# The first half of each RMSNorm moved into the matmul pass ahead of it, in a decoder layer on eight cores

## The chip, the cores and the metric

The kernel runs on all 8 cores of one Trainium2 chip, one batch element per core, with no communication between them. The metric is the device time in microseconds of the slowest core. Each core has TensorE (PE in the profile, with PEld for its weight loads), VectorE (DVE), ScalarE (ACT), GpSimd (POOL, which here only issues the weight DMAs) and SyncE (SP, which issues the loads of x and the stores of the output).

## The reference

One decoder layer on x (8 x 4096 x 1024, float32). Each of the four steps normalises x first, and adds its result to x; a last RMSNorm ends the layer.

```python
x = x + 0.5 * swiglu(rmsnorm(x, ffn1_norm), ffn1_w1, ffn1_w3, ffn1_w2)   # d_ff = 2816
x = x + hybrid_mixer(rmsnorm(x, mix_norm), ...)     # gated linear attention + causal pooling, merged by gates
x = x + cross_attention(rmsnorm(x, xa_norm), rmsnorm(mem, mem_norm), ...)  # 4 heads, 256 memory tokens
x = x + 0.5 * swiglu(rmsnorm(x, ffn2_norm), ffn2_w1, ffn2_w3, ffn2_w2)
out = rmsnorm(x, final_norm)

rmsnorm(x, g) = x * rsqrt(mean(x * x, axis=-1) + 1e-6) * g
swiglu(h, w1, w3, w2) = (silu(h @ w1) * (h @ w3)) @ w2
```

## The kernel before, in words

A core works through its 4096 tokens in four tiles of T = 1024, each taken through the whole layer. x lies transposed in SBUF for the length of a tile: `xT` (1024 channels as 8 chunks of 128 partitions, 1024 tokens, float32). A tile has two halves of SUB = 512 tokens, called chunk 0 and chunk 1 of a norm and s = 0 and s = 1 of a matmul pass; a matmul streams 512 tokens into one PSUM bank.

The order of the work is written out by hand. The program is recorded by a small scheduler (`Sched`): each engine gets its instructions in the order in which the code records them, and a wait is put in front of an instruction for each buffer that it reads or writes and that another engine has still to finish. Nothing is reordered. A matmul group records its matmuls at L106, a group of transposes at L122, every DMA at L134, so these three lines stand for most of the kernel in the profile.

One norm of one chunk is three pieces (`norm_pieces`): `p_sq` squares the chunk on ACT in two instructions (L349); `p_ones` sums over channels with 8 matmuls against a matrix of ones; `p_rest` takes Ln (L361) and Exp (L363) on ACT and then writes the normalised chunk with 8 DVE instructions (L369), into `hT` (bf16), or into `xT` itself for the final norm. `rmsnorm_T` runs chunk 0 whole, and of the last chunk only `p_sq`; `p_ones` and `p_rest` of it are deferred (`run_deferred`) into the matmuls of the next stage: after 3 groups in `proj_multi`, after 4 groups in `ffn`, after the second block in `store_tile`. The outputs of the mixer and of the cross attention have a hook already (`tail_hook`) that runs chunk 0 of the norm after them inside their s = 1 groups.

Stages of a tile: `load_tile` (64 float32 transposes of x into PSUM, ACT copies one half of each 128-token block to `xT` at L562, DVE the other at L565), `ffn(0)`, `mixer`, `xattn`, `ffn(1)`, `store_tile` (final norm, 64 transposes, copies into two staging buffers at L587 and L590, eight stores).

`ffn(l)` has two passes. The first (p1) takes 22 column groups of w1 and w3; for each, 8 + 8 matmuls, a Silu on ACT (L475) and a product on DVE (L478) into `gated`. The second (p2) is the down projection: for each of 8 output chunks m it loads one weight slab of w2 (22 x 128 columns, 704 KB), runs a group of 22 matmuls for s = 0 and one for s = 1, and adds each result into `xT` on DVE (L491).

Weights go through a ring of NSLOT = 5 slots, `slot0` to `slot4`. `wload` takes the next slot in turn and issues its DMA on the POOL queue. This waits until the slot's last reader is done, and everything behind it on that queue waits with it. `wpre` issues a load ahead of its use: `mix_q` and `mix_k` are issued in the mixer's first lines, ahead of its norm, and `ffn_pre` does the same for w1 and w3.

Of the kernel before, what the change touches and what calls it, by code (L numbers as in the profile page):

```python
# [8 lines left out]
ALU = mybir.AluOpType  # L9
# [3 lines left out]
T = 1024  # L13
SUB = 512
NSUB = T // SUB
DFF = 2816
NJ = DFF // 128
# [3 lines left out]
NSLOT = 5  # L21
SLOT_ELEMS = 4096

O_G_FFN1, O_G_MIX, O_G_XA, O_G_MEM, O_G_FFN2, O_G_FIN = 0, 8, 16, 24, 32, 40
# [143 lines left out]
def build_program(nt=SEQ // T, stage=99):  # L168
    nc = bass.Bass("TRN2", target_bir_lowering=False)
    S = Sched(nc)  # L170
# [29 lines left out]
    xT = sb("xT", [128, 8, T], F32)  # L200
# [40 lines left out]
    gated, gated_b = ov("gated", 0, [128, NJ, T], BF16, nb=NJ * NSUB)  # L241
# [42 lines left out]
    def psum():  # L284
        i = bank_rr[0] % 8
        bank_rr[0] += 1
        return banks[i], bank_b[i]
# [4 lines left out]
    xT_b = [[Buf(f"xT{m}_{s}") for s in range(NSUB)] for m in range(8)]  # L292
# [7 lines left out]
    slot_rr = [0]  # L300

    pre_issued = {}

    def wload(parts, key=None):
        if key is not None and key in pre_issued:
            return pre_issued.pop(key)
        i = slot_rr[0] % NSLOT
        slot_rr[0] += 1
        st = slots[i]
        S.dma("pool", [(vf(st), src) for (vf, src) in parts], [], [slot_b[i]], f"dma:slot{i}")  # L310
        return st, slot_b[i]

    def wpre(key, parts):
        pre_issued[key] = wload(parts)

    def v3(st, a, b):
        return st[:, 0:a * b].rearrange("p (a b) -> p a b", a=a)
# [66 lines left out]
    def rmsnorm_T(src3, src_bufs_fn, ntok, goff, dst3, dst_bufs_fn, chunks=None, defer_last=False):  # L384
        nch = (ntok + SUB - 1) // SUB
        cl = list(range(nch) if chunks is None else chunks)
        for c in cl:
            pcs = norm_pieces(src3, src_bufs_fn, ntok, goff, dst3, dst_bufs_fn, c)
            if defer_last and c == cl[-1]:
                pcs[0]()  # L390
                deferred.append(pcs[1])
                deferred.append(pcs[2])
            else:
                for p in pcs:
                    p()
# [7 lines left out]
    hdst = lambda lo, hi: hT[:, :, lo:hi]  # L403
    hdb = lambda c: [hT_b[c][0]] * 4 + [hT_b[c][1]] * 4

    def norm_x_to_h(goff, chunks=None):
        S.label = S.label.split("/")[0] + "/norm"
        rmsnorm_T(xsrc, xbufs, T, goff, hdst, hdb, chunks=chunks, defer_last=True)
# [44 lines left out]
        for jp in range(2):  # L453
            wpre(("ffn", l, jp), ffn_parts(l, jp))

    def ffn(l):
        w1v, w3v, w2v = kview(w1_d[l]), kview(w3_d[l]), kview(w2_d[l])
        S.label = f"ffn{l}/p1"
        pairs = [(0, 1), (2, 3), (4, 5), (6, 7), (8, 9), (10,)]
        for pair in pairs:  # L460
            loaded = [wload(ffn_parts(l, jp), key=("ffn", l, jp)) for jp in pair]
            for s in range(NSUB):
                for jp, (st, sbuf) in zip(pair, loaded):
                    sv = v3(st, 8, 512)
                    for jj in range(2):
                        j = jp * 2 + jj
                        rhs = lambda kc, s=s: hT[:, kc, s * SUB:(s + 1) * SUB]
                        b1, bb1 = psum()
                        S.mm([(b1[:], sv[:, kc, jj * 128:(jj + 1) * 128], rhs(kc), kc == 0, kc == 7) for kc in range(8)],
                             [sbuf] + hT_b[s], [bb1])  # L470
                        b3, bb3 = psum()
                        S.mm([(b3[:], sv[:, kc, 256 + jj * 128:256 + (jj + 1) * 128], rhs(kc), kc == 0, kc == 7)
                              for kc in range(8)], [sbuf] + hT_b[s], [bb3])
                        slt, slb = sl_t[(j * NSUB + s) % 2]
                        S.op("act", lambda e, b1=b1, slt=slt: e.activation(out=slt[:], in_=b1[:], func=AF.Silu),  # L475
                             [bb1], [slb[0]])
                        gb = gated_b[j * NSUB + s]
                        S.op("dve", lambda e, b3=b3, slt=slt, j=j, s=s: e.tensor_tensor(  # L478
                            out=gated[:, j, s * SUB:(s + 1) * SUB], in0=b3[:], in1=slt[:], op=ALU.mult),
                            [bb3, slb[0]], [gb])  # L480
                        if s == 0 and j == 1:
                            run_deferred()
        S.label = f"ffn{l}/p2"
        for m in range(8):
            st, sbuf = wload([(lambda st: v3(st, NJ, 128), w2v[:, :, m * 128:(m + 1) * 128])])
            sv = v3(st, NJ, 128)
            for s in range(NSUB):
                bk, bb = psum()
                S.mm([(bk[:], sv[:, j, :], gated[:, j, s * SUB:(s + 1) * SUB], j == 0, j == NJ - 1)
                      for j in range(NJ)], [sbuf] + [gated_b[j * NSUB + s] for j in range(NJ)], [bb])  # L490
                S.op("dve", lambda e, bk=bk, m=m, s=s: e.scalar_tensor_tensor(  # L491
                    out=xT[:, m, s * SUB:(s + 1) * SUB], in0=bk[:], scalar=0.5, in1=xT[:, m, s * SUB:(s + 1) * SUB],
                    op0=ALU.mult, op1=ALU.add), [bb], [xT_b[m][s]])

    def proj_parts(wv_cols, nchunk, kch):
        return [(lambda st: v3(st, kch, nchunk * 128), wv_cols)]
# [55 lines left out]

    def load_tile(t):
        S.label = "load"
        for blk in range(T // 128):
            src_t, src_b = xpf[blk]
            s = (blk * 128) // SUB
            for half in range(2):
                bk, bb = psum()
                S.tr([(bk[:, i * 128:(i + 1) * 128], src_t[:, (half * 4 + i) * 128:(half * 4 + i + 1) * 128], identF)  # L560
                      for i in range(4)], [src_b[0]] + CB, [bb])
                fn = lambda e, bk=bk, half=half, blk=blk: e.activation(  # L562
                    out=xT[:, half * 4:half * 4 + 4, blk * 128:(blk + 1) * 128],
                    in_=bk[:].rearrange("p (a b) -> p a b", a=4), func=AF.Copy)
                fn2 = lambda e, bk=bk, half=half, blk=blk: e.tensor_copy(  # L565
                    out=xT[:, half * 4:half * 4 + 4, blk * 128:(blk + 1) * 128],
                    in_=bk[:].rearrange("p (a b) -> p a b", a=4))
                wb = [xT_b[half * 4 + i][s] for i in range(4)]
                if half == 0:
                    S.op("act", fn, [bb], wb)  # L570
                else:
                    S.op("dve", fn2, [bb], wb)

    def store_tile(t, final_norm=True):
        S.label = "store"
        if final_norm:
            rmsnorm_T(xsrc, xbufs, T, O_G_FIN, xsrc, xbufs, defer_last=True)
        for blk in range(T // 128):
            r0 = t * T + blk * 128
            si = blk % 2  # L580
            s = (blk * 128) // SUB
            for half in range(2):
                bk, bb = psum()
                S.tr([(bk[:, i * 128:(i + 1) * 128], xT[:, half * 4 + i, blk * 128:(blk + 1) * 128], identF)
                      for i in range(4)], [xT_b[half * 4 + i][s] for i in range(4)] + CB, [bb])
                if half == 0:
                    S.op("act", lambda e, bk=bk, si=si: e.activation(out=stg[si][:, 0:512], in_=bk[:], func=AF.Copy),  # L587
                         [bb], [stg_b[si]])
                else:
                    S.op("dve", lambda e, bk=bk, si=si: e.tensor_copy(out=stg[si][:, 512:1024], in_=bk[:]),  # L590
                         [bb], [stg_b[si]])
            S.dma("sp", [(out_d[r0:r0 + 128, :], stg[si][:])], [stg_b[si]], [], f"dma:out{si}")
            if blk == 1:
                run_deferred()
# [23 lines left out]
    def mixer(t):  # L618
# [1 line left out]
        winv = kview(win_d)  # L620
        wpre("mix_q", proj_parts(winv[:, :, 0:512], 4, 8))
        wpre("mix_k", proj_parts(winv[:, :, 512:1024], 4, 8))
        norm_x_to_h(O_G_MIX)
        S.label = "mix/proj1"
        def ev_qk(si, m, s, bk, bb):
            if si == 0:
# [6 lines left out]
        st, sbuf = wload([(lambda st: v3(st, 8, 16), winv[:, :, 3072:3088])])  # L633
        sv = v3(st, 8, 16)
        S.op("dve", lambda e: e.memset(aT[:], 1.0), [], [aT_b[0]])
        for s in range(NSUB):
            bk, bb = psum()
# [3 lines left out]
        for nh in range(2):  # L641
            st, sbuf = wload([(lambda st: v3(st, 8, 512), winv[:, :, 1024 + nh * 512:1024 + (nh + 1) * 512])])
            sv = v3(st, 8, 512)
# [319 lines left out]
    for t in range(nt):  # L963
        load_tile(t)
        if stage >= 1:
            S.label = "ffn0"
            ffn_pre(0)
            norm_x_to_h(O_G_FFN1)
            ffn(0)
        if stage >= 2:  # L970
            mixer(t)
        if stage >= 3:
            xattn()
        if t + 1 < nt:
            prefetch_tile(t + 1)
        if stage >= 4:
            S.label = "ffn1"
            norm_x_to_h(O_G_FFN2, chunks=(1,))
            ffn(1)
        store_tile(t, final_norm=(stage >= 5))  # L980
    fin = []
    for key in ("dma:out0", "dma:out1"):
# [55 lines left out]
```

How the kernel before makes its waits and increments, by code:

```python
                def body(e, prog=prog, own=own):  # L153
                    for item in prog:
                        if item[0] == "wait":
                            e.wait_ge(self.semh[item[1]], item[2])
                        elif item[0] == "ins":
                            ins = item[1](e)
                            if item[2]:
                                ins.then_inc(own, 1)
                        else:
                            ins = item[1](e)
                            ins.then_inc(self.semh[item[2]], 16)
```

## Time and profile before

| | us |
|---|---|
| time of the runs, median of 2 (3869.55 to 3870.26) | 3869.91 |
| the profiled execution's own time | 3892.22 |
| its span on the slowest core (core 3) | 3890.7 |
| spans of the eight cores | 3861.0 to 3890.7 |
| PE busy | 3468.4 (89%) |
| DVE busy | 1382.7 (36%) |
| ACT busy | 913.1 (23%) |

The rows of the trace below are of core 3, the slowest core of that one execution. Times inside it are counted from the span's start; the 1.5 us between span and time lie around it.

### The profile page before, as it was taken

To read this page: it belongs to the slowest core of one execution; us is meant where nothing else is said; L and a number is where in the kernel's file an instruction comes from. 1 tells how busy PE (TensorE), PEld (TensorE's weight loads), DVE (VectorE), ACT (ScalarE), POOL (GpSimd) and SP (SyncE) were. 2 spreads that over 40 slices of the span, in tenths; PEclk is the share of its full clock that TensorE was granted. 3 is DMA by queue.
4 is the path that set the end of the run, shared out by engine and by line. 5 is a ranking of instruction groups with operands and counts; after the bars stand their busy time and mean duration, and the time that the engine had idled before them with its cause. 6 is when DMAs were issued, how large, how long until landed. Compare 5 with 4: busy or idle time off the path is not lost.

```text
span 3890.7 us, 43423 instructions; the slowest of 8 cores (3861.0 to 3890.7 us)
## 1 busy us (share of the span) xinstructions
PE 3468.4 (89%) x16248; PEld 1621.8 (42%) x16248; DVE 1382.7 (36%) x1852; ACT 913.1 (23%) x1317; POOL 320.5 (8%) x338
## 2 busy tenths in 40 slices
PE   4999889899699979989969996989997999798997
PEld 2443444344344344434434434434443434443443
DVE  2212355621321253561142126464123212746312
ACT  2111432210310243121031024222113113412211
POOL 1010000011011000001101100000110110000110
PEclk8899889999899979999989997999998999699998
DMA  9465526457457523636736651373682776054562
GB/s 156 51 61 65 69 29 118 50 66 71 87 65 71 75 34 51 116 36 75 80 67 76 68 75 22 56 119 45 72 95 55 73 74 76 2 70 61 66 66 59
DMA packets 465787, 265.02 MB, mean 68 GB/s; under 512 B 192800, under 2 KB 454960, under 8 KB 465584
## 3 DMA queue, kind: packets, MB, share of 16 engines
q0 software_dynamic: 455936, 227.19, 50.8%
q1 hardware_dynamic: 9648, 35.06, 2.6%
q8 instruction: 135, 2.21, 0.2%
q14 instruction: 68, 0.56, 0.0%
HBM read 472.61 MB, written 16.78 MB: 126 GB/s over the span
## 4 chain that ended last, share of the span: by engine, by line
PE 78%; DVE 13%; ACT 4%; issue 3%; DMA 1%; DVEq 0%; SPq 0%; ACTq 0%
PE psum_all L106 77%; DVE sb_hT L369 3%; DVE ov_rz L942 2%; DVE sb_xT L369 1%; PE psum_all L122 1%; DVE ov_onT L784 1%; DVE sb_Sbf L761 1%; DVE sb_S L760 1%; ACT ov_sq L349 1%; ACT L361 1%; DMA ov_stg<-mem 1%; DVE sb_S L763 1%; ACT ov_rstd L363 1%; DVE ov_xo L948 1%; DMA out<-ov_stg 1%
## 5 line engine op out<-in xcount | busy, mean ns | idle before, releaser
L106 PE MATMUL psum_all<-sb_hT,sb_slot 128*128 128x512 bf16 (+1 forms) x8512 | 1909.6, 388 | 105.7 <-DVE sb_hT L369 98.7
L106 PEld LDWEIGHTS psum_all<-sb_hT,sb_slot 128*128 128x128 bf16 (+1 forms) x8512 | 845.7, 100 | 1165.4 <-issue 249.0
L106 PE MATMUL psum_all<-ov_gated,sb_slot 128*128 128x512 bf16 x2816 | 609.1, 379 | 0.0
L478 DVE TENSOR_TENSOR ov_gated<-psum_all,ov_sl 128x512 bf16<-128x512 f32 x352 | 243.4, 691 | 979.3 <-PE psum_all L106 946.5
L475 ACT ACTIVATE ov_sl<-psum_all 128x512 bf16<-128x512 f32 x352 | 210.2, 597 | 989.1 <-PE psum_all L106 941.6
L106 PEld LDWEIGHTS psum_all<-ov_gated,sb_slot 128*128 128x128 bf16 x2816 | 275.4, 98 | 332.3
L134 POOL DMA_DIRECT2D sb_slot<-ffn_w x240 | 239.7, 1002 | 2109.4 <-PE psum_all L106 2107.0
L349 ACT ACTIVATE ov_sq<-sb_xT 128x2048 bf16<-128x2048 f32 x80 | 148.1, 1899 | 980.3 <-DVE sb_xT L491 584.3
L491 DVE SCALAR_TENSOR_TENSOR sb_xT<-psum_all,sb_xT 128x512 f32<-128x512 f32 x128 | 88.6, 692 | 518.7 <-PE psum_all L106 518.7
L369 DVE SCALAR_TENSOR_TENSOR sb_hT<-sb_xT,sb_small,ov_rstd 128x512 bf16<-128x512 f32 x256 | 189.5, 751 | 183.1 <-ACT ov_rstd L363 162.6
L106 PE MATMUL psum_all<-ov_xo,sb_slot 128*128 128x512 bf16 x512 | 119.2, 396 | 15.8 <-DVE ov_xo L948 15.8
L106 PE MATMUL psum_all<-ov_ogT,sb_slot 128*128 128x512 bf16 x512 | 121.0, 379 | 0.0
L106 PE MATMUL psum_all<-ov_smka,ov_vtok 128*128 128x128 bf16 x256 | 49.7, 282 | 71.4 <-DVE ov_onT L784 69.2
L942 DVE RECIPROCAL ov_rz<-psum_all 128x512 f32<-128x512 f32 x32 | 107.2, 3349 | 14.2 <-PE psum_all L106 14.2
L106 PE MATMUL psum_all<-ov_tga,sb_slot 128*128 128x512 bf16 x512 | 111.8, 379 | 0.0
L106 PE MATMUL psum_all<-sb_slot,sb_hT 128*128 128x512 bf16 x512 | 111.2, 379 | 0.0
L106 PE MATMUL psum_all<-ov_sq,sb_onesD 128*128 128x512 bf16 (+1 forms) x328 | 87.3, 415 | 26.7 <-ACT ov_sq L349 25.8
L122 PE MATMUL psum_all<-sb_small,sb_xT 128*128 128x128 f32 x256 | 47.1, 357 | 60.4 <-DVE sb_xT L369 60.4
L883 DVE SCALAR_TENSOR_TENSOR ov_t<-ov_tga,psum_all 128x512 f32<-128x512 bf16 x64 | 44.0, 688 | 151.9 <-ACT ov_zT L862 141.4
L134 POOL DMA_DIRECT2D sb_slot<-w_in x48 | 41.9, 874 | 555.9 <-PE psum_all L106 555.9
L106 PEld LDWEIGHTS psum_all<-ov_xo,sb_slot 128*128 128x128 bf16 x512 | 51.5, 101 | 83.2 <-issue 28.0
L106 PEld LDWEIGHTS psum_all<-ov_tga,sb_slot 128*128 128x128 bf16 x512 | 50.1, 98 | 60.4
(124 smaller groups left out, 2178.8 us busy)
## 6 DMA issues: line engine op xcount, KB each, us to landing
sb_slot<-ffn_w POOLq DMA_DIRECT2D x176, 512.0 KB, 10.8
sb_slot<-ffn_w POOLq DMA_DIRECT2D x64, 704.0 KB, 10.0
sb_slot<-w_in POOLq DMA_DIRECT2D x44, 1024.0 KB, 11.3
ov_xpf<-x SPq DMA_DIRECT2D x32, 512.0 KB, 12.7
out<-ov_stg SPq DMA_DIRECT2D x32, 512.0 KB, 2.8
sb_slot<-w_up_a POOLq DMA_DIRECT2D x8, 1024.0 KB, 11.1
sb_slot<-w_mix_out POOLq DMA_DIRECT2D x8, 1024.0 KB, 14.7
sb_slot<-xa_wq POOLq DMA_DIRECT2D x8, 1024.0 KB, 24.1
```

Source lines behind the costliest of these rows:

```text
L106: ("ins", (lambda e, o=o, l=l, r=r, st=st, sp=sp: e.matmul(o, l, r, start=st, stop=sp)), i == n - 1)
L122: self.prog[eng].append(("ins", (lambda e, o=o, a=a, idn=idn: e.transpose(o, a, idn)), i == n - 1))
L134: self.prog[queue].append(("dma", (lambda e, o=o, i=i: e.dma_start(out=o, in_=i)), key))
L349: S.op("act", lambda e, hf=hf: e.activation(out=sq[:, hf * 4:hf * 4 + 4, 0:w], in_=src3(lo, hi)[:, hf * 4:hf * 4 + 4, :], func=AF.Square), ...
L361: S.op("act", lambda e: e.activation(out=lnv[:, 0:w], in_=bk[:, 0:w], func=AF.Ln, bias=EPS), [bb], [lnv_b[0]])
L363: S.op("act", lambda e: e.activation(out=rstd[:, 0:w], in_=lnv[:, 0:w], func=AF.Exp, scale=-0.5), [lnv_b[0]], [rstd_b[0]])
L369: S.op("dve", lambda e, kc=kc: e.scalar_tensor_tensor(out=dst3(lo, hi)[:, kc, :], in0=src3(lo, hi)[:, kc, :], scalar=gvec(goff, kc), in1=r ...
L475: S.op("act", lambda e, b1=b1, slt=slt: e.activation(out=slt[:], in_=b1[:], func=AF.Silu), [bb1], [slb[0]])
L478: S.op("dve", lambda e, b3=b3, slt=slt, j=j, s=s: e.tensor_tensor(out=gated[:, j, s * SUB:(s + 1) * SUB], in0=b3[:], in1=slt[:], op=ALU.mult),
L491: S.op("dve", lambda e, bk=bk, m=m, s=s: e.scalar_tensor_tensor(out=xT[:, m, s * SUB:(s + 1) * SUB], in0=bk[:], scalar=0.5, in1=xT[:, m, s ...
L883: S.op("dve", lambda e, ba=ba, m=m, s=s: e.scalar_tensor_tensor(out=t1[:], in0=tga[:, m, sl(s)], scalar=1.0, in1=ba[:], op0=ALU.add, op1=A ...
L942: S.op("dve", lambda e, bz=bz, rz=rz: e.reciprocal(out=rz[:], in_=bz[:]), [bzb], [rz_b[0]])
```

## The change

`ffn` gets an argument `next_pcs`, the three pieces of chunk 0 of the norm that follows. Its second pass no longer takes s = 0 and s = 1 of one m together: it runs s = 0 for m = 0 to 7, with the eight loads; then records `p_sq` of the next norm; then runs s = 1 for m = 7 down to 0. The slabs of m = 3 to 7 are still in the five slots; those of m = 2, 1 and 0 are loaded a second time, into the slots of m = 7, 6 and 5 as these come free. `p_ones` and `p_rest` are recorded after the second group of the s = 1 pass. `mixer` and `store_tile` then norm chunk 1 only. `load_tile` records `p_sq` of the first norm's chunk 0 ahead of block 4 and the other two pieces ahead of block 6, and the norm ahead of `ffn(0)` does chunk 1 only.

```diff
-    def wload(parts, key=None):
+    def wload(parts, key=None, slot=None):
...
-        i = slot_rr[0] % NSLOT
-        slot_rr[0] += 1
+        if slot is None:
+            i = slot_rr[0] % NSLOT
+            slot_rr[0] += 1
+        else:
+            i = slot
...
-    def ffn(l):
+    def ffn(l, next_pcs=None):
...
+        held = {}
         for m in range(8):
-            st, sbuf = wload([(lambda st: v3(st, NJ, 128), w2v[:, :, m * 128:(m + 1) * 128])])
-            sv = v3(st, NJ, 128)
-            for s in range(NSUB):
...
+            st, sbuf = wload(w2parts(m))
+            held[m] = (st, sbuf, last_slot[0])
+            p2group(m, 0, st, sbuf)
+        if next_pcs is not None:
...
+            next_pcs[0]()
...
+        resident = set(range(8 - NSLOT, 8))
+        reload_q = [m for m in range(8 - NSLOT - 1, -1, -1)]
+        for idx, m in enumerate(range(7, -1, -1)):
+            st, sbuf, si = held[m]
+            p2group(m, 1, st, sbuf)
+            if m in resident and reload_q:
+                m2 = reload_q.pop(0)
+                st2, sbuf2 = wload(w2parts(m2), slot=si)
+                held[m2] = (st2, sbuf2, si)
+            if idx == 1 and next_pcs is not None:
...
+                next_pcs[1]()
+                next_pcs[2]()
...
     def load_tile(t):
         S.label = "load"
+        pcs = norm_pieces(xsrc, xbufs, T, O_G_FFN1, hdst, hdb, 0) if stage >= 1 else None
         for blk in range(T // 128):
+            if pcs is not None and blk == 4:
+                pcs[0]()
+            if pcs is not None and blk == 6:
+                pcs[1]()
+                pcs[2]()
...
-            rmsnorm_T(xsrc, xbufs, T, O_G_FIN, xsrc, xbufs, defer_last=True)
+            rmsnorm_T(xsrc, xbufs, T, O_G_FIN, xsrc, xbufs, chunks=(1,), defer_last=True)
...
-        norm_x_to_h(O_G_MIX)
+        norm_x_to_h(O_G_MIX, chunks=(1,))
...
-            norm_x_to_h(O_G_FFN1)
-            ffn(0)
+            norm_x_to_h(O_G_FFN1, chunks=(1,))
+            ffn(0, norm_pieces(xsrc, xbufs, T, O_G_MIX, hdst, hdb, 0) if stage >= 2 else None)
...
-            ffn(1)
+            ffn(1, norm_pieces(xsrc, xbufs, T, O_G_FIN, xsrc, xbufs, 0) if stage >= 5 else None)
```

## Rows read from the trace of the kernel before

**Rows 1.** The page: busy time, the granted clock in 40 slices, the weight queue.
```profile
PE 3468.4 (89%) x16248; PEld 1621.8 (42%) x16248; DVE 1382.7 (36%) x1852; ACT 913.1 (23%) x1317; POOL 320.5 (8%) x338
...
PEclk8899889999899979999989997999998999699998
...
q0 software_dynamic: 455936, 227.19, 50.8%
```

**Rows 2.** Timeline where ffn(0) meets the mixer, second tile: start, duration, engine, count, idle before.
```profile
1213.90 76.14 PE L106 MATMUL psum_all<-ov_gated,sb_slot 128*128 128x512 bf16 x352
...
1290.15 0.69 DVE L491 SCALAR_TENSOR_TENSOR sb_xT<-psum_all,sb_xT 128x512 f32<-128x512 f32 x1 [4.06 <-PE psum_all L106]
...
1294.63 3.69 ACT L349 ACTIVATE ov_sq<-sb_xT 128x2048 bf16<-128x2048 f32 x2
1294.91 6.56 DVE L369 SCALAR_TENSOR_TENSOR sb_hT<-sb_xT,sb_small,ov_rstd 128x512 bf16<-128x512 f32 x8 [4.07 <-ACT ov_rstd L363]
```

**Rows 3.** Stretches there: us, PE, PEld, DVE, ACT, POOL busy (count), clock, DMA share, GB/s.
```profile
1290.05:1301.62 11.57, 1.89 (x9) 0.74 (x10) 6.62 (x9) 6.11 (x5) 0.87 (x1) 0.81 0.86 113
1301.62:1309.68 8.06, 8.06 (x24) 2.99 (x25) 0.00 (x0) 1.20 (x2) 0.00 (x0) 0.64 0.00 1
...
354.99:361.93 6.94, 6.94 (x25) 2.79 (x25) 0.00 (x0) 1.19 (x2) 0.00 (x0) 0.74 0.01 3
```

**Rows 4.** Timeline of the final norm and the store, first tile.
```profile
997.26 1.89 PE L106 MATMUL psum_all<-ov_sq,sb_onesD 128*128 128x512 bf16 x8
...
1011.86 2.93 PE L106 MATMUL psum_all<-ov_sq,sb_onesD 128*128 128x512 bf16 x8
...
1016.42 6.74 DVE L369 SCALAR_TENSOR_TENSOR sb_xT<-sb_xT,sb_small,ov_rstd 128x512 f32<-128x512 f32 x8 [3.48 <-ACT ov_rstd L363]
```

**Rows 5.** Timeline of the load of x, second tile, then first tile.
```profile
1033.54 6.05 DVE L565 COPY sb_xT<-psum_all 128x512 f32<-128x512 f32 x8
...
1038.10 3.70 ACT L349 ACTIVATE ov_sq<-sb_xT 128x2048 bf16<-128x2048 f32 x2
...
1041.94 3.22 PE L106 MATMUL psum_all<-ov_sq,sb_onesD 128*128 128x512 bf16 x8 [4.05 <-ACT ov_sq L349]
...
1053.38 6.91 PE L106 MATMUL psum_all<-sb_hT,sb_slot 128*128 128x512 bf16 x20 [8.21 <-DVE sb_hT L369]
...
67.04 0.69 DVE L565 COPY sb_xT<-psum_all 128x512 f32<-128x512 f32 x1 [0.36 <-PE psum_all L122]
...
71.19 3.70 ACT L349 ACTIVATE ov_sq<-sb_xT 128x2048 bf16<-128x2048 f32 x2
```

**Rows 6.** Timeline of the mixer-to-attention norm, which has the hook already, second tile.
```profile
1623.06 1.89 PE L106 MATMUL psum_all<-ov_sq,sb_onesD 128*128 128x512 bf16 x8 [1.56 <-ACT ov_sq L349]
```

**Rows 7.** Weight loads: one w2 load alone, all in a second pass, two 1024 KB loads in succession.
```profile
1218.00:1224.00 6.00, 6.00 (x29) 2.72 (x28) 0.94 (x2) 0.00 (x0) 0.00 (x0) 1.00 1.34 122
...
sb_slot<-ffn_w POOLq DMA_DIRECT2D x4, 704.0 KB, 9.9
...
sb_slot<-w_mix_out POOLq DMA_DIRECT2D x1, 1024.0 KB, 13.3
sb_slot<-w_mix_out POOLq DMA_DIRECT2D x1, 1024.0 KB, 17.1
```

**Rows 8.** Spans and mean granted clock of two cores.
```profile
core 3: 3890.7 us, clock 0.928
...
core 5: 3861.0 us, clock 0.937
```

**Rows 9.** The chain that ended last: ffn(0) of the first tile, then ffn(0) of the second.
```profile
108.99 234.42 PE psum_all L106 x992
...
1074.09 215.95 PE psum_all L106 x992
```

**Rows 10.** Stretches inside ffn(0), first tile, columns as in rows 3.
```profile
125.00:150.00 25.00, 25.00 (x97) 10.39 (x96) 4.15 (x6) 3.58 (x6) 1.75 (x2) 0.81 0.61 71
225.00:250.00 25.00, 25.00 (x117) 11.33 (x116) 4.84 (x7) 4.26 (x8) 2.68 (x2) 1.00 0.52 49
```

More of the change, by code:

```diff
@@ L302, in build_program @@
     pre_issued = {}
-    def wload(parts, key=None):
+    def wload(parts, key=None, slot=None):
         if key is not None and key in pre_issued:
             return pre_issued.pop(key)
-        i = slot_rr[0] % NSLOT
-        slot_rr[0] += 1
+        if slot is None:
[3 more added lines that the diff above has]
+            i = slot
         st = slots[i]
         S.dma("pool", [(vf(st), src) for (vf, src) in parts], [], [slot_b[i]], f"dma:slot{i}")
+        last_slot[0] = i
         return st, slot_b[i]
+    last_slot = [0]
     def wpre(key, parts):
@@ L483, in ffn, with w2parts @@
         S.label = f"ffn{l}/p2"
-        for m in range(8):
-            st, sbuf = wload([(lambda st: v3(st, NJ, 128), w2v[:, :, m * 128:(m + 1) * 128])])
-            sv = v3(st, NJ, 128)
-            for s in range(NSUB):
[L488 to L493, printed above, removed]
+        def w2parts(m):
+            return [(lambda st: v3(st, NJ, 128), w2v[:, :, m * 128:(m + 1) * 128])]
@@ new lines, in p2group @@
+        def p2group(m, s, st, sbuf):
+            sv = v3(st, NJ, 128)
+            bk, bb = psum()
+            S.mm([(bk[:], sv[:, j, :], gated[:, j, s * SUB:(s + 1) * SUB], j == 0, j == NJ - 1)
+                  for j in range(NJ)], [sbuf] + [gated_b[j * NSUB + s] for j in range(NJ)], [bb])
+            S.op("dve", lambda e, bk=bk, m=m, s=s: e.scalar_tensor_tensor(
+                out=xT[:, m, s * SUB:(s + 1) * SUB], in0=bk[:], scalar=0.5, in1=xT[:, m, s * SUB:(s + 1) * SUB],
+                op0=ALU.mult, op1=ALU.add), [bb], [xT_b[m][s]])
@@ new lines, in ffn @@
+        held = {}
+        for m in range(8):
+            st, sbuf = wload(w2parts(m))
+            held[m] = (st, sbuf, last_slot[0])
+            p2group(m, 0, st, sbuf)
+        if next_pcs is not None:
+            lab = S.label
+            S.label = lab.split("/")[0] + "/tailnorm"
+            next_pcs[0]()
+            S.label = lab
+        resident = set(range(8 - NSLOT, 8))
[8 more added lines that the diff above has]
+            if idx == 1 and next_pcs is not None:
+                lab = S.label
+                S.label = lab.split("/")[0] + "/tailnorm"
+                next_pcs[1]()
+                next_pcs[2]()
+                S.label = lab
```

## The prediction

> **What bounds the kernel now.** I read the page first. PE is busy 89% of the span, DVE 36%, ACT 23% [rows 1], so what counts is where PE stands still and at what clock it starts again. The digits of the granted clock dip at the same places in every tile [rows 1]. The timelines there show three norms whose chunk 0 nothing covers, and I took the stretches around them for the clock.
>
> *ffn(0) to mixer.* The second pass is dense: 352 matmuls in 76.14 us, 0.2163 us each, so a group of 22 takes 4.76 us [rows 2]. It ends at 1290.05. From there to 1301.62 lie 11.57 us, in which PE works 1.89 us (the 8 ones-matmuls) and else waits for Ln, Exp and the 8 DVE instructions [rows 2, 3]. Then it starts cold: 24 matmuls take 8.06 us at a granted clock of 0.64, against 24 x 0.2163 = 5.19 us [rows 2, 3].
>
> *ffn(1) to store.* The second pass ends where the ones-matmuls of chunk 0 start, 997.26. Those of chunk 1 come at 1011.86, 14.6 us later, since the transposes of the store need chunk 0 normalised in place [rows 4].
>
> *Load.* The squares of chunk 0 start at 1038.10, when all eight blocks are copied, though chunk 0 is the first four; PE then waits 4.05 and 8.21 us [rows 5].
>
> **The change part by part.** I count from the end of the last matmul of the second pass, E; in the changed kernel this end contains the 8 ones-matmuls of chunk 0, so it comes 1.89 us later.
>
> *Mixer (4 times).* Chunk 0 is squared on ACT while the s = 1 pass runs: the last s = 0 result is added 0.8 us after its group (0.10 + 0.69 [rows 2]), the squares take 3.7 us [rows 2], and the ones-matmuls are recorded 2 groups = 9.5 us in, so PE doesn't wait. Ln, Exp and the 8 DVE instructions (6.56 us [rows 2]) lie beside groups of 4.76 us. The adds of the following groups queue behind those 8 and come up to 6 us late; PE has 8 banks and needs a new one only every 4.76 us, and the rest of the pass is 28 us, so this costs nothing. The gap of 11.57 becomes the moved 1.89: 9.68 us saved. The cold start goes too: 8.06 - 5.19 = 2.87 us, in the first tile 6.94 - 5.19 = 1.75 us [rows 3]. Sum: 4 x 9.68 + 3 x 2.87 + 1.75 = 49.1 us.
>
> What is late next? Chunk 1. Its squares can't start before the last add, E + 0.8, so they end at E + 4.6; the first three groups of the mixer (24 matmuls, 5.19 us) cover that by 0.6 us. Then ones (1.89), Ln, Exp and DVE: from the end of the ones to the first DVE instruction 1.6 us, as at 1014.79 to 1016.42 [rows 4], plus 6.56, which is E + 15.2; s = 1 of the mixer starts after 8 groups and the ones, E + 15.7. Both covers are thin. The nearest row for their failing is the same handover between mixer and attention, where the squares come late and PE waits 1.56 us [rows 6]. There five adds of short groups are queued behind the DVE work; here only one add is open. Value 0, bound 1.56 x 4 = 6 us lost.
>
> *Store (4 times).* Transposes of blocks 0 and 1 run at once. The squares of chunk 1 end at E' + 4.6, with E' = E + 1.89, so the second ones-matmuls start at E + 6.6 and not at E + 14.6: 8.0 us saved. Everything after them hangs on them as before (Ln, Exp, 6.74 us of DVE [rows 4], the transposes of block 4, the stores), in the last tile too, which is the kernel's end. PE stands still some 2.8 us before them, less than now; they take 2.93 us now and 1.89 warm [rows 4, 2], so 0 to 1.0 us more. Value 8.5, sum 34 us.
>
> *Load (4 times).* The squares can start after the fourth of the eight DVE copies: 1033.54 + 6.05 / 2 = 1036.57, plus 0.1; now 1038.10, so 1.45 us earlier. In the first tile the fourth copy ends at 67.73 and the squares start at 71.19 [rows 5]: 3.35 us. This is small because ones, Ln, Exp and DVE still follow one another with only two blocks of transposes beside them, and the 6.55 us of DVE now stand ahead of the copies of blocks 6 and 7. These are 1.5 us, put off the squares of chunk 1 to some 5 us after ffn(0) starts, and are needed after 4 groups (6.9 us warm, more here, where PE starts cold). Sum 3 x 1.45 + 3.35 = 7.7 us; bounds 0 (the order on DVE takes it back) and 13 (the ones-matmuls at 1.89 and not at 3.22 [rows 5, 2], in four loads).
>
> *Weight loads in the second pass.* A slab now serves one group (4.76 us) and not two. With S the start of the pass, m = 0 to 3 are there as today; m = 4 is issued at S + 0.9, and m = 5 to 7 each one group later, where today it is two. A load lands after 9.9 us, and its data flow for about 6 us [rows 7]. At one per 6 us they land at S + 11, 17, 23 and 29; they are needed at S + 19.0, 23.8, 28.6 and 33.3. Slack 4 us at least: cost 0. They would begin to cost at (33.3 - 5) / 4 = 7.1 us of data per load.
>
> *The three reloads* (24 in all, 17 MB beside 227 MB [rows 1], some 6 us each) are issued after groups 1, 2 and 3 of the s = 1 pass and needed after groups 5, 6 and 7: 4 groups = 19 us against 9.9. Cost 0. They stand on POOL's queue ahead of `mix_q`, which waits for the slot of m = 3. That is free after the fifth group, so `mix_q` is issued 3 groups = 14.3 us before E' and `mix_k` right behind it. Two 1024 KB loads in succession took 13.3 and 17.1 us [rows 7]: `mix_q` is there 1 us before it is needed, `mix_k` at E' + 4 where the fifth group wants it at E' + 8.8. Cost 0, bound 17.1 - 14.3 = 2.8 us in each mixer, 11 us. Between ffn(1) and the next ffn(0) lie some 56 us (997.26 to 1053.38 [rows 4, 5]); nothing is late there.
>
> The number of weight loads into the array, matmuls, ACT and DVE instructions is unchanged, and so is that of Ln/Exp table loads, as each norm still meets one.
>
> **Sum.** 49.1 + 34 + 7.7 = 91 us off the profiled execution's 3892.2: 3801. That execution is 22 us over the median of the runs, and its slowest core shows why: ffn(0) of the first tile took 234.42 us there against 215.95 in the second tile [rows 9], with a granted clock of 0.81 where it is later 1.00 [rows 10]; core 5 ended 30 us before it [rows 8]. The saving has nothing to do with that, so from the median: 3869.9 - 91 = **3779 us**. With every bound at its bad end (6 lost in the mixer, 32 in the store, 3 in the load) the saving is 78, with every one at its good end 98: 3772 to 3792.
>
> **The rivals.**
> *Weights late.* For: the second pass asks for slabs at twice today's pace, on eight cores at once, and `mix_q` has 1 us to spare. Against: its data take 6 us of each 4.76 us interval only for four loads in a row. If one load took 8 us, m = 7 would land at S + 37: 3.7 us in each of 8 passes, 30 us; with the mixer's 11, half of both is 20: 3799.
> *Store and load give little.* Another wait takes the place of the one removed: the stores through two staging buffers, or chunk 1's norm. For: the store has ACT copies, DVE copies and output DMAs in one chain. Against: at 1016.42 all that follows starts from that DVE work [rows 4]. Mixer alone, 49: 3821.
> *More than the sum.* Each removed stand-still also ends a cold start further on, 2.9 us as in the mixer [rows 3], at 8 more places: 3756.
> *Slower: the clock under denser load.* PE is granted 0.81 in a dense stretch of the first tile, where 97 matmuls fit in 25 us and not 117 [rows 10]. This lies between the engine's two levels. At 0.81 an FFN takes 215.95 / 0.81 = 266.6 us, 50.7 us more. If removing the rests brought that clock back, the saving is gone after 91 / 50.7 = 1.8 of the 8 FFNs; with all eight, 3779 + 406 = 4185. Against: the second passes, the densest stretches, run at 1.00 from the first tile's end on [rows 7, 10], and the rests removed are some 22 us in a tile of some 960.
> The Trainium skill speaks for this rival (TensorE: Matmul & The Clock Gate, "Seeing it yourself"): once three cores of a die run dense matmuls, a current limit takes the die to 13/16 of 2.4 GHz and holds it while the load lasts. By that rule the kernel before should stand at 0.81 in all FFNs; the trace agrees for the first 200 us only and differs after them.
>
> **How the numbers follow.** Forecast 0.66, weights late 0.11, store and load little 0.10, more than the sum 0.08, slower by the clock 0.05. Two per cent, about what a measurement of this kernel can tell from no change, is 77 us, the line at 3792.5. The forecast lies below it but for 0.06, *more* does wholly, and of *weights late* 0.02: faster by over 2% 0.70. Within 2%: 0.06 + 0.09 + 0.10 = 0.25. Slower 0.05. The range takes in *more* and *weights late* and stops short of the other two: 3755 to 3808.
>
> **What would show it.** Right: in the mixer's stage no idle of PE over 1 us between L491's last add and the first `hT` matmul, and that one at clock 1.00; 40 idle us less on `sb_hT` matmuls; ones-matmuls of chunk 1 in the store some 6.6 us, not 14.6, after the end of the pass (the moved 1.89 counted); 264 `ffn_w` issues and not 240; squares of chunk 0 in the load beside L565 copies. Wrong: PE idle put down to a DMA into `sb_slot` inside the second pass; landings of the 704 KB loads over 14 us; a granted clock under 1.00 in an FFN after the first tile.

## The result, and the profile after

The changed kernel takes 0.9859 of the time of the kernel before (95% interval 0.9843 to 0.9875): its runs lie at 3812 to 3817 us, those of before at 3868 to 3871. That is 55 us less where 91 were forecast, outside the range of 3755 to 3808, and less than the two per cent that the prediction took as its line. In some executions the cores of one die run slower, whatever the kernel, and all times and ratios here leave those out; among the others the kernel before takes either 3869 us or some 20 us more, which widens the intervals of e1 to e4 below.

The profiled execution's span is 3814.3 us, and the eight cores lie within 13 us of one another (3801.3 to 3814.3). No core shows the stretch of 0.81 that stood in the kernel before's first tile [rows 10], so the two spans are not compared; the stages are.

To find where the expected gain went I cut both traces at the same points on PE and took each stage's length on all eight cores. The points are the start of each second pass of an FFN and the deferred ones-matmuls of the norm behind it. Medians over the cores, in us:

| stage | before | after | forecast | change |
|---|---|---|---|---|
| start to the first second pass | 242.4 | 240.5 | -3.4 | -1.9 |
| ffn(0) second pass to the mixer's deferred ones, four tiles | 381.7 | 331.6 | -49.1 | -50.1 |
| from there to ffn(1)'s second pass, four tiles | 2245.4 | 2246.2 | 0 | +0.8 |
| ffn(1) second pass to the next ffn(0)'s deferred ones, three times | 428.5 | 426.4 | -29.9 | -2.1 |
| from there to ffn(0)'s second pass, three times | 451.9 | 453.9 | 0 | +2.0 |
| ffn(1) second pass to the end, last tile | 116.0 | 109.6 | -8.5 | -6.4 |

One row fails: the three places where a store is followed by another tile. 28 of the 36 missing us are there. The last tile, which has the same store but no tile after it, kept most of its gain. The third row has no edit in it; over all kernels of this document it lies between 2240 and 2250 us, so sums of medians are not read closer than a few us.

The handover from ffn(0) to the mixer after, in PE's timeline (second tile, core 0); this answers to rows 2:

```profile
1254.70 1.46 PE L106 MATMUL psum_all<-ov_gated,sb_slot 128*128 128x512 bf16 x6
1255.99 5.34 PE L106 MATMUL psum_all<-sb_hT,sb_slot 128*128 128x512 bf16 x23
1261.17 1.89 PE L106 MATMUL psum_all<-ov_sq,sb_onesD 128*128 128x512 bf16 x8
```

No idle time stands before any of the three; the mixer's first matmuls follow the last of the second pass and take 5.2 us, at a granted clock of 1.00 (before: 8.06 us at 0.64 [rows 3]), and the ones-matmuls of chunk 1 don't wait for their squares. Both the 9.68 us and the cold start are gone.

The store after, on all engines' timelines (core 0, first tile; the second pass ends at 959.39); this answers to rows 4:

```profile
945.70 3.50 POOL L134 DMA_DIRECT2D sb_slot<-ffn_w  x4 [8.06 <-PE psum_all L106]
959.93 5.25 POOL L134 DMA_DIRECT2D sb_slot<-ffn_w  x6 [10.74 <-PE psum_all L122]
...
964.24 1.87 PE L106 MATMUL psum_all<-ov_sq,sb_onesD 128*128 128x512 bf16 x4 [3.10 <-ACT ov_sq L355]
...
965.34 34.49 SPq L134 DMA_DIRECT2D out<-ov_stg  x8
...
966.33 1.44 PE L106 MATMUL psum_all<-ov_sq,sb_onesD 128*128 128x512 bf16 x3 [0.22 <-issue]
...
974.93 0.60 ACT L627 ACTIVATE ov_stg<-psum_all 128x512 f32<-128x512 f32 x1 [5.70 <-DMA out<-ov_stg]
...
976.54 0.60 ACT L627 ACTIVATE ov_stg<-psum_all 128x512 f32<-128x512 f32 x1 [1.02 <-DMA out<-ov_stg]
...
986.90 0.60 ACT L627 ACTIVATE ov_stg<-psum_all 128x512 f32<-128x512 f32 x1 [9.76 <-DMA out<-ov_stg]
...
987.64 3.65 PE L122 MATMUL psum_all<-sb_small,ov_xpf 128*128 128x128 f32 x16 [5.64 <-ACT ov_stg L627]
...
988.37 0.60 ACT L627 ACTIVATE ov_stg<-psum_all 128x512 f32<-128x512 f32 x1 [0.87 <-DVE ov_stg L630]
...
996.52 0.60 ACT L627 ACTIVATE ov_stg<-psum_all 128x512 f32<-128x512 f32 x1 [7.55 <-DMA out<-ov_stg]
```

The norm itself went nearly as forecast: its deferred ones-matmuls come 4.9 us after the pass. But the eight stores span 34.49 us on SP's queue, and the copies of later blocks wait for their buffers. The second row shows what is new: as the pass ends POOL issues six DMAs, three weight slabs (each two DMAs of 512 KB) for the next tile's ffn(0), and the first store follows 5.4 us later. In the kernel before the slabs went out one at a time, the third at 978.71, the fourth and fifth as below. The fifth goes out at the pass's end there too, but the first store follows only 13.6 us later, at 1011.30, since chunk 0 is normed in between (POOL's timeline, core 3):

```profile
988.20 1.75 POOL L134 DMA_DIRECT2D sb_slot<-ffn_w  x2 [7.75 <-PE psum_all L106]
997.71 1.75 POOL L134 DMA_DIRECT2D sb_slot<-ffn_w  x2 [7.76 <-PE psum_all L106]
```

The issue groups of the page say the same for the whole kernel. Before, then after:

```profile
out<-ov_stg SPq DMA_DIRECT2D x32, 512.0 KB, 2.8
```

```profile
sb_slot<-ffn_w POOLq DMA_DIRECT2D x88, 704.0 KB, 10.2
...
out<-ov_stg SPq DMA_DIRECT2D x32, 512.0 KB, 7.1
```

A store lands after 7.1 us and not 2.8, in the median of all four tiles; in the last tile, where no slab runs beside it, it is 2.7 after as before. That this reaches PE shows in its idle time ahead of the next tile's transposes of x, which wait for ACT's copies of the blocks to be stored. Before, then after, whole kernel, slowest core:

```profile
L122 PE MATMUL psum_all<-sb_small,ov_xpf 128*128 128x128 f32 x256 | 32.4, 281 | 6.0 <-ACT ov_stg L587 4.8 <-DVE ov_stg L590 1.0
...
L122 PE MATMUL psum_all<-sb_small,ov_xpf 128*128 128x128 f32 x256 | 44.7, 353 | 29.8 <-ACT ov_stg L627 29.8
```

The 23.8 us more of idle time make up most of the 28. Ten-microsecond stretches from the end of the pass show for how long (after, core 0; columns as in rows 3):

```profile
959.40:969.40 10.00, 6.68 (x39) 4.44 (x38) 1.98 (x3) 5.91 (x6) 5.25 (x6) 0.83 1.21 142
969.40:979.40 10.00, 3.73 (x19) 3.44 (x19) 7.30 (x10) 1.19 (x2) 0.00 (x0) 0.75 1.17 195
979.40:989.40 10.00, 4.36 (x25) 4.08 (x24) 1.02 (x2) 1.19 (x2) 0.00 (x0) 0.67 1.20 199
989.40:999.40 10.00, 4.03 (x19) 3.58 (x18) 1.71 (x4) 1.87 (x4) 0.00 (x0) 0.67 0.87 192
999.40:1009.40 10.00, 6.37 (x31) 4.59 (x31) 4.01 (x7) 6.40 (x7) 0.00 (x0) 0.67 0.20 82
```

The DMA share (the packets' times added up, over what 16 engines have) is 1.2 for the first 30 us behind the pass. In the kernel before, on core 0, the pass ends at 975.1 and the first store goes out at 989.3; the stretches around it read 0.26 and 0.23:

```profile
985.10:995.10 10.00, 7.20 (x35) 5.37 (x36) 3.73 (x6) 2.98 (x6) 0.00 (x0) 0.64 0.26 105
995.10:1005.10 10.00, 4.19 (x21) 4.01 (x22) 6.66 (x10) 0.69 (x2) 0.00 (x0) 0.70 0.23 95
```

### The profile page after: what moved, and what is told of

It is laid out like the page before. It is cut to its first block, busy times and chain, and to the rows that moved or that the text cites. A ratio compares the mean times of both kernels' runs of the same rounds, so it can differ in the third digit from the quotient of the medians.

```text
span 3814.3 us, 43281 instructions; the slowest of 8 cores (3801.3 to 3814.3 us)
## 1 busy us (share of the span) xinstructions
PE 3414.8 (90%) x15951; PEld 1623.2 (43%) x16248; DVE 1381.1 (36%) x1852; ACT 913.6 (24%) x1317; POOL 352.8 (9%) x362
## 4 chain that ended last, share of the span: by engine, by line
PE 78%; DVE 11%; ACT 4%; issue 4%; DMA 3%; DVEq 0%; SPq 0%; ACTq 0%
PE psum_all L106 77%; DVE sb_hT L375 3%; DVE ov_rz L982 2%; DMA out<-ov_stg 2%; DVE ov_onT L824 1%; DVE sb_Sbf L801 1%; DVE sb_S L800 1%; PE psum_all L122 1%; ACT ov_sq L355 1%; DVE sb_S L803 1%; DMA ov_stg<-mem 1%; DVE ov_xo L988 1%; DVE ov_kT L746 0%; ACT ov_eb L740 0%; ACT L367 0%
## 5 line engine op out<-in xcount | busy, mean ns | idle before, releaser
L106 PE MATMUL psum_all<-sb_hT,sb_slot 128*128 128x512 bf16 (+1 forms) x8340 | 1865.3, 383 | 71.1 <-DVE sb_hT L375 53.4
L134 POOL DMA_DIRECT2D sb_slot<-ffn_w x264 | 272.0, 1036 | 2185.4 <-PE psum_all L106 2151.5
L106 PEld LDWEIGHTS psum_all<-ov_xo,sb_slot 128*128 128x128 bf16 x512 | 51.8, 102 | 84.3 <-issue 29.9
L106 PEld LDWEIGHTS psum_all<-sb_slot,sb_hT 128*128 128x128 bf16 x512 | 49.8, 98 | 61.2 <-issue 1.7
L106 PEld LDWEIGHTS psum_all<-ov_tga,sb_slot 128*128 128x128 bf16 x512 | 50.1, 98 | 60.4
## 6 DMA issues: line engine op xcount, KB each, us to landing
sb_slot<-ffn_w POOLq DMA_DIRECT2D x88, 704.0 KB, 10.2
sb_slot<-w_in POOLq DMA_DIRECT2D x44, 1024.0 KB, 11.5
```

The costliest lines, as they stand in the source:

```text
L106: ("ins", (lambda e, o=o, l=l, r=r, st=st, sp=sp: e.matmul(o, l, r, start=st, stop=sp)), i == n - 1)
L134: self.prog[queue].append(("dma", (lambda e, o=o, i=i: e.dma_start(out=o, in_=i)), key))
```

## The experiments

My theory after this reading: in the split pass the slot that the third slab of the next tile takes is in use up to the pass's end, and the fourth and fifth wait behind it, so all three are issued there, and their data meet the output stores; a slow store then holds a staging buffer, and that is on the path. The rivals: the second pass, the reloads or the clock took the gain, and the slow stores only go along with it.

**e1_hold: the slabs wait for the stores.**

```diff
+        for pi, pair in enumerate(pairs):
+            if l == 0 and pi == 1:
+                S._deps("pool", hold, [])
+                hold.clear()
...
+        for key in ("dma:out0", "dma:out1"):
+            b = Buf(key)
+            b.w = (key, S.dmacnt[key])
+            hold.append(b)
```

> The changed kernel with one edit: in ffn(0) of tiles 1 to 3 the loads of the third, fourth and fifth weight slab (3 x 1024 KB) wait until the stores of the tile before have landed; in the changed kernel they go out the moment the second pass of ffn(1) ends. Theory (the slabs' data and the eight output stores share the DMA engines, and the store chain goes through two staging buffers, so each slower store is on the path): store landing back from 7.1 to about 2.8 us, and from the start of ffn(1)'s second pass to the next tile's second ones-matmuls about 132 us instead of 145: ratio to before 0.976 (3780 us from 3870). Rival A (the second pass itself or the clock eats the gain): store landing falls but the ratio stays at 0.986. Rival B (the held slabs come late for the third column group of ffn(0)): a new wait of PE there, ratio over 0.980.

Measured: ratio 0.9752 (0.970 to 0.9805), runs from 3782 us. The stage that had failed took 398.1 us in its three places (medians over the cores, as in the table), 30.4 less than before where 29.9 were forecast. POOL's timeline and the stretches behind the pass (core 1, pass ends at 960.0):

```profile
992.15 5.25 POOL L134 DMA_DIRECT2D sb_slot<-ffn_w  x6 [42.34 <-PE psum_all L122]
...
970.00:980.00 10.00, 3.75 (x20) 3.40 (x19) 7.21 (x10) 0.84 (x2) 0.00 (x0) 0.76 0.17 70
```

The six DMAs come 32 us later, and the load beside the stores is 0.17 where it was 1.17. Landing of the stores:

```profile
out<-ov_stg SPq DMA_DIRECT2D x32, 512.0 KB, 3.1
```

Rival A falls: pass and reloads are as they were, and yet the stage has its gain. Rival B falls too: the third column group starts without a wait, and the stage behind it (deferred ones to second pass) took 151.3 us as after.

**e2_late_loads: the collision alone, in the kernel before.**

```diff
+            if l == 0 and pi == 1:
+                S._deps("pool", hold, [])
+                hold.clear()
...
+                if blk == 0 and half == 0:
+                    b = Buf("hold")
+                    b.w = ("pe", S.cnt["pe"])
+                    hold.append(b)
```

> The kernel before with one edit: the same three slab loads, which go out there during the second pass of ffn(1) as its slots come free, wait for the first transposes of the store, some 4 us ahead of the first output store, as they do in the changed kernel. Nothing of the split pass, of the norms or of the reloads is in it. Theory (collision of slabs and stores): store landing from 2.8 to about 7 us, 10 to 13 us in each of three tiles, 30 to 39 us slower: ratio 1.008 to 1.010. Rival (the lost gain lies in the split pass, the reloads or the clock): no change, ratio 1.000.

Measured: ratio 1.0072 (1.0026 to 1.0117), most runs at 3900 to 3905 us (the lowest 3899.5 against 3869.3, 30 more). The stage went from 428.5 to 458.0 us, 29.5 more; all others stayed within 2 us each. The stores, and a stretch on core 1 that begins 20 us behind the pass's end:

```profile
out<-ov_stg SPq DMA_DIRECT2D x32, 512.0 KB, 6.9
...
990.70:1000.70 10.00, 4.69 (x25) 4.51 (x26) 6.41 (x9) 1.20 (x2) 0.00 (x0) 0.66 1.16 186
```

With nothing of the change but the moment at which three slabs are loaded, the kernel before loses what the changed kernel failed to win: 29.5 against 27.8 us. The edit of e1_hold takes the loss away and this one brings it about, so the collision is the cause.

**e3_ffn0_only: half of the change.**

```diff
+        if next_pcs is None:
+            for m in range(8):
+                st, sbuf = wload(w2parts(m))
+                p2group(m, 0, st, sbuf)
+                p2group(m, 1, st, sbuf)
+            return
...
-            ffn(1, norm_pieces(xsrc, xbufs, T, O_G_FIN, xsrc, xbufs, 0) if stage >= 5 else None)
+            ffn(1)
```

> The changed kernel with ffn(1) and the store as before: only ffn(0) has the split pass with the mixer's chunk 0 norm in it, and load_tile has its edit. Theory: mixer 49 us and load 8 us stay, the store costs what it did, no slab collides with a store: ratio 0.985, the same as the whole change although half of its norm moves are undone. Rival (the split of ffn(1) brings its 34 us and ffn(0)'s split costs elsewhere): ratio 0.993 or more.

Measured: ratio 0.9857, but from few runs (0.977 to 0.9944), which doesn't exclude the rival's 0.993. The trace does: the four handovers to the mixer take 331.6 us as after, the last tile 116.0 as before, and the stores land after 2.8 us. The three places between ffn(1) and the next tile take 424.1 us against 426.4 after. So moving the final norm as well lost some 2 us there, won 6 in the last tile, and was worth little in the change as it stands.

**e4_load_only: the load's edit alone.**

```diff
+            if blk == 4:
+                pcs[0]()
+            if blk == 6:
+                pcs[1]()
+                pcs[2]()
```

> The kernel before with the edit of load_tile alone (squares of chunk 0 ahead of block 4, ones-matmuls and the rest ahead of block 6). As predicted: 1.45 us in three tiles and 3.35 in the first, 7.7 us: ratio 0.998. Rival (DVE's eight instructions ahead of the last two blocks' copies take it back by delaying chunk 1): ratio 1.000, with squares of chunk 1 and the wait ahead of s = 1 later by as much.

Measured: ratio 0.9932 (0.9892 to 0.9971), most runs at 3855 to 3856 us; lowest against lowest it is 14 us (3854.9, 3869.3), a ratio of 0.996. By stages it is more than forecast: 3.0 us at the first tile, and 2.4, 2.6 and 4.1 at the others, 12.1 in all. The rival falls. PE in the first tile (core 1 of this kernel, then core 1 of the kernel before):

```profile
69.25 2.54 PE L106 MATMUL psum_all<-ov_sq,sb_onesD 128*128 128x512 bf16 x8 [3.07 <-ACT ov_sq L349]
...
80.41 8.82 PE L106 MATMUL psum_all<-sb_hT,sb_slot 128*128 128x512 bf16 x32 [5.86 <-DVE sb_hT L369]
```

```profile
71.19 3.21 PE L106 MATMUL psum_all<-ov_sq,sb_onesD 128*128 128x512 bf16 x8 [4.05 <-ACT ov_sq L349]
82.61 8.35 PE L106 MATMUL psum_all<-sb_hT,sb_slot 128*128 128x512 bf16 x32 [8.21 <-DVE sb_hT L369]
```

PE rests 3.07 and 5.86 us where it rested 4.05 and 8.21, since two blocks of transposes now lie between. The granted clock over the ones-matmuls is 0.71 here and was 0.56. How much of the surplus is the clock and how much the order was not separated.

**e5_one_slab: one slab of the three beside the stores.** The lines shown differ from e1_hold; the loop around them takes the slabs one by one.

```diff
-            if l == 0 and pi == 1:
+                if l == 0 and jp == 3:
                     S._deps("pool", hold, [])
                     hold.clear()
```

> e1_hold with one slab of the three let go: the third slab's load goes out when the second pass of ffn(1) ends, as in the changed kernel, and the fourth and fifth wait for the stores. Theory: a slab's data flow for some 7 us after 4 us of start, so they are through at about 11 us, while the stores that matter (blocks 2 and 3, whose buffers blocks 4 and 5 wait for) are issued at 17 us: only the first two stores are slow, and those are not on the path. From the pass's end to the ones-matmuls ahead of the next s = 1: 54 to 57 us as in e1_hold (three slabs: 67.6, 67.1, 64.2), ratio 0.977. Rival (every slab costs its third, 3 to 4 us per tile): 58 to 60 us, ratio 0.980.

Measured: too few runs for an interval; the lowest is 3782.8, as that of e1_hold (3782.3). From the start of ffn(1)'s second pass to the next tile's deferred ones-matmuls: 134.4, 132.4 and 133.0 us against 133.1, 132.4 and 132.6. One slab costs 1.7 us over three tiles, not a third of 28. A view of the stores (tile `out`: who waited, and landing least, median, most):

```profile
  ACT ov_stg L633: 49.6, 19
...
DMA to landing us min/median/max: 2.6/3.3/8.7
```

Single stores are still slow, up to 8.7 us, but ACT's waits that end with a store's landing come to 49.6 us, as in e1_hold (54.1) and before (50.7), and not to 87.4 as after. In the first tile of core 0 the first two stores land after 7.6 and 8.5 us and the third, issued 11.5 us after the first, after 2.7. So the cost doesn't go by the amount of data alone; that it depends on what flows when a buffer is needed again fits these landings, but a smaller amount and an earlier end came together in this run.

**e6_stg4 and e7_hold_stg4: four staging buffers.** The first is the changed kernel with this edit alone, the second has the edit of e1_hold as well.

```diff
-    stg_o = [ov(f"stg{i}", 16 + 4 * i, [128, D], F32) for i in range(2)]
+    stg_o = [ov(f"stg{i}", 16 + 4 * i, [128, D], F32) for i in range(4)]
...
-            si = blk % 2
+            si = blk % 4
```

The wait for the last stores at the kernel's end then names four buffers as well.

> The changed kernel with four staging buffers for the stores and not two (16 KB of the arena that only ffn and the mixer use otherwise); the slabs still go out beside the stores. Theory (a slow store costs only because the copies of a later block wait for its buffer): store landing stays at 6 to 8 us, but blocks 4 and 5 no longer wait, only 6 and 7 do: 10 us less per tile in tiles 0 to 2, 3 to 6 in the last, ratio 0.976. Rival (the slabs slow the store's stage in another way): ratio 0.984.

> Both edits: the held loads of e1_hold and the four staging buffers of e6_stg4. Theory: in e1_hold the copies of blocks 4 to 7 still wait 9.4, 2.2 and 2.4 us for a store to land though it takes only about 3 us; without these waits 5 to 6 us less in each of four tiles, 20 to 24 us on top of e1_hold: ratio 0.970 to 0.972. Rival (the copies on ACT and DVE or the store queue itself are the pace then): ratio 0.975.

Measured: e6_stg4 0.9784 (0.9767 to 0.9801), at 3784 to 3789 us. The stores are as slow as after or slower, and yet the stage takes 406.9 us and not 426.4:

```profile
  ACT ov_stg L627: 35.2, 9
DMA to landing us min/median/max: 2.7/8.3/13.7
```

That is 6.5 us per tile where I expected 10, and the expected 0.976 lies just outside the interval. The rival's 0.984 lies outside it too: buffers take away a part of the loss.

e7_hold_stg4 takes 0.9726 (0.9709 to 0.9742) of the time before, all four runs within 3763 to 3765 us. It beats both kernels and is the fastest found.

```profile
  ACT ov_stg L631: 5.4, 3
DMA to landing us min/median/max: 2.7/3.4/5.6
```

ACT's waits for stores, 54.1 us in e1_hold, are 5.4 here, and four buffers gave 19 us (3782 to 3763), a little under the 20 to 24 expected. Together the four kernels make a square of the stage that had failed, three places, in us:

| | two buffers | four buffers |
|---|---|---|
| slabs beside the stores | 426.4 | 406.9 |
| slabs held | 398.1 | 385.3 |

The slabs cost 28.3 us with two buffers and still 21.6 with four. ACT's waits for stores, 35.2 us against 5.4, are large enough for these 21.6, but that all of them go through the buffers isn't shown. And four buffers give 12.8 us where no slab is in the way: two were too few already.

## Why the prediction was wrong

*Mixer: right.* 49.1 forecast, 50.1 measured; chunk 1, which I saw as late next with 0.5 us of cover, was never late. PE's idle time ahead of `sb_hT` matmuls fell from 105.7 to 71.1 us on the slowest cores, 35 where I expected 40.

*Weight loads in the second pass and the reloads: right.* A pass takes 77.86 us in every tile, which is 76.14 [rows 2] and the moved ones-matmuls. The 704 KB loads land after 10.2 us in the median, and matmuls on `ov_gated` have 3.0 us of idle before them in the whole kernel, none of it put down to a load. There are 264 `ffn_w` issues. `mix_q` took 12.1 us in the second tile, within its 14.3.

*Load: right in kind, mis-sized.* 7.7 forecast, 12.1 measured in e4_load_only.

*Store: right where it stands alone, mis-sized.* In the last tile 6.4 us and not 8.5. The ones-matmuls don't get warmer but colder: PE rests 3.10 us before them and they take 3.5 us (two rows, 964.24 to 967.77, granted clock 0.53) against 2.93 [rows 4], where 1.89 was my good end. Against the 0.5 us that I had counted on, this is 1.1 us if it holds in the last tile too; the rest of the missing 2.1 was not followed up.

*The step that failed* is one sentence: "Between ffn(1) and the next ffn(0) lie some 56 us; nothing is late there." I had worked out when each slab is needed, and for `mix_q` when its slot comes free, but only asked whether the loads would be late. I didn't ask what they would run into.

By the code, the third slab takes the slot into which m = 0 was reloaded, whose last reader is the last group of the pass; the slots of m = 2 and m = 1, free two groups and one group earlier, go to the fifth and fourth slab, which stand behind the third on POOL's queue. And the moved norm brings the first store from 14.0 us behind the pass's end to 6.0. The three slabs are in good time for ffn(0), and stand in the way of stores around which the DMA share had been 0.2 to 0.3, their own included.

The Trainium skill has the rule (Trainium Kernel Development and Optimization, "Key Constraints"): DMAs issued from SP, ACT and POOL run on the same 16 engines and interleave. The traces agree for the two that issue here at this point, SP and POOL: a store lands after 2.8 us alone, and after 7.1 in the median of the kernel where slabs run beside it.

The collision cost 28 us; with the slabs held back the three stages gave 30.4 us, and the whole kernel 87 us (3869 to 3782) against the 91 forecast. That 30.4 is so near the forecast of 29.9 is in part luck: the load's share of it was 9.1 us in e4_load_only where 4.4 were forecast, which leaves some 21 for the store, if the two add up, where 25.5 were.

*The rivals.* The time came out near that of "store and load give little" (3821, chance 0.10), and that rival named what happened, another wait at the two staging buffers, though not the slabs behind it. I set against it that all work after 1016.42 starts from the DVE instructions [rows 4]. But behind them each store has to land before its buffer is used again: ACT's waits that a store's landing ended came to 50.7 us in the kernel before already (a part of that passes before the store is issued), which I hadn't looked up:

```profile
  ACT ov_stg L587: 50.7, 13
```

The sum's bad end had a slip as well: it counts a saving of 3 us for the load, whose stated bound is 0, and leaves out the 11 us of `mix_k`. Neither bears on the miss. The rival of a limited clock did not occur: stretches of 20 us in the split pass of ffn(0), in the second, third and fourth tile, read 1.00 on all eight cores; two of them on core 0:

```profile
1200.00:1220.00 20.00, 19.89 (x93) 9.07 (x93) 2.77 (x4) 2.67 (x2) 0.00 (x0) 1.00 0.42 41
...
3070.00:3090.00 20.00, 19.89 (x93) 9.02 (x93) 2.77 (x4) 0.00 (x0) 1.49 (x2) 1.00 1.03 94
```

Nor was the 0.81 of the kernel before a matter of the whole die: in the stretch of [rows 10] from 125 to 150 us, cores 2 and 3 read 0.81 and the six others 1.00.

## What to carry to other kernels

A change in the order in which slots are read moves the loads of whatever comes next: work out not only whether each load is in time, but which transfers it now runs beside, and which buffer waits for those. On a queue that issues in order, one slot that comes free late holds back all loads behind it; giving the third slab a slot that is free earlier is a cheaper cure that was not tried. Where a prefetch has much time to spare, let it wait for the short transfers on the path; and where a short transfer is on the path at all, give it enough buffers that its landing time doesn't count.

## What the runs showed of the hardware

A 512 KB store lands after 2.8 us in the median of the kernel before (5.2 at most). Where three 1024 KB weight slabs are issued just ahead of the stores in three of the four tiles, the median over all four is 7.1 us (10.5 at most), and 8.3 us (13.7 at most) with four staging buffers. The same 3 MB issued 32 us later cost nothing that the stages show, and one slab of the three costs 1.7 us over three tiles.

The granted clock of eight ones-matmuls after a rest of PE differs from row to row. After a rest of 1.56 us, in the handover between mixer and cross attention, they took 1.89 us at 1.00 [rows 6]. After a rest of 3.10 us in the store of the changed kernel they took 3.5 us at 0.53, near the lower level of 1.2 GHz (0.50), though the transposes before the rest had run at 1.00. After 3.07 us in the load of e4_load_only they took 2.54 us at 0.71.
